# Second-table rows on TensorE behind the heads, row order, and order of loads, in a two-layer transformer step

### What does this kernel compute?

```python
def one_block(xb):
    q = (xb @ p['peer_w_q']).reshape(128, 8, 2, 128)
    s = jnp.einsum('thpd,pnd->thpn', q, p['peer_sub_keys'])
    sv, si = lax.top_k(s, 16)
    cand = sv[:, :, 0, :, None] + sv[:, :, 1, None, :]
    cid = si[:, :, 0, :, None] * 128 + si[:, :, 1, None, :]
    fv, fi = lax.top_k(cand.reshape(128, 8, 256), 16)
    eid = jnp.take_along_axis(cid.reshape(128, 8, 256), fi, -1)
    gate = jax.nn.softmax(fv, -1)
    act = jax.nn.gelu(jnp.einsum('thkd,td->thk', p['peer_u'][eid], xb))
    return jnp.einsum('thk,thkd->td', gate * act, p['peer_v'][eid])
```

### What was edited?

In the steps that attend and route, the second table's rows behind the attention heads all go to TensorE (before, every second one). Rows of the two tables alternate for any number of heads (before, in groups of 16 unless there are 8 heads). The queries and bias rows are asked for ahead of the vectors of the ended block; VectorE does four shares of rows before it waits for the bias rows; the first two pieces of the query weights are asked for when the output projection is done, not when the modulated result is. The core of the diff (every use of `on_pe(kind, k)` becomes `E.on_pe[r]`, and the 8-, 5- and 4-head steps that attend and route pass `all_from=tail_at(heads)`):

```diff
-def row_order(heads, turn):
+def row_order(heads):
...
     while v:
-        order += u[:turn] + v[:turn]
-        u, v = u[turn:], v[turn:]
+        order += u[:1] + v[:1]
+        u, v = u[1:], v[1:]
     return order
 
-def on_pe(kind, k):
-    return kind == "v" and k % BY_PE == 0
...
-        self.order = row_order(heads, 1 if heads == PH else TOPK)
+        self.order = row_order(heads)
-        self.by_dve, self.by_pe = [], []
+        self.by_dve, self.by_pe, self.on_pe = [], [], []
+        self.diags = [0] * heads
         d = p = 0
-        for kind, _, k in self.order:
-            if on_pe(kind, k):
+        for r, (kind, h, k) in enumerate(self.order):
+            self.on_pe.append(kind == "v" and (k % BY_PE == 0 or r >= self.target(all_from)))
+            if self.on_pe[r]:
                 p += 1
+                self.diags[h] = p
...
+def tail_at(heads):
+    return 3 * H * SHARES[heads][0]
...
                         if h >= 2:
-                            dve.wait_ge(diag_done, (h - 1) * TOPK // BY_PE)
+                            dve.wait_ge(diag_done, E.diags[h - 2])
...
+            OPENING = 4
...
                 @block.sync
                 def _(sp):
-                    experts_sync(sp, E)
...
                         lay(band[:, :], a["c_band"][:, ds(NLAT * P - b * P, lat)], x_loaded)
+                    experts_sync(sp, E)
...
+                    sp.wait_ge(y_done, 1)
+                    for c in range(Q_BUFS):
+                        queries_in(c)
                     sp.wait_ge(xnew_done, 1)
+                    lay(skT, a["skT"][L, :, :, :], piece_in[Q_PIECES])
                     sp.dma_start(of_block(x_dram, b), xs[:, :]).then_inc(stored, 16)
-
-                    sp.wait_ge(x2_done, 1)
-                    for c in range(Q_PIECES):
-                        if c >= Q_BUFS:
-
-                            sp.wait_ge(q_done, c - Q_BUFS + 1)
-                        lay(w_q[c].rearrange("p k n -> p (k n)"), a["w_q"][L, c, :, :], piece_in[c])
-                        if c == 0:
-                            lay(skT, a["skT"][L, :, :, :], piece_in[Q_PIECES])
+                    for c in range(Q_BUFS, Q_PIECES):
+                        sp.wait_ge(q_done, c - Q_BUFS + 1)
+                        queries_in(c)
...
+                    rows(OPENING)
                     if not context:
                         dve.wait_ge(x_loaded, 32)
                     negate_max(0)
```

More of the change, by code:

```diff
@@ L80, in row_order, with __init__ @@
     while v:
-        order += u[:turn] + v[:turn]
-        u, v = u[turn:], v[turn:]
-    return order
-def on_pe(kind, k):
-    return kind == "v" and k % BY_PE == 0
+        order += u[:1] + v[:1]
+        u, v = u[1:], v[1:]
+    return order
 class Experts:
-    def __init__(self, layer, block, first, heads, begin=False, end=False, ended=None, slots=RING, landings=None):
+    def __init__(self, layer, block, first, heads, begin=False, end=False, ended=None, slots=RING, landings=None, all_from=256):
         self.layer, self.block, self.first, self.heads = layer, block, first, heads
         self.begin, self.end, self.ended = begin, end, ended
-        self.order = row_order(heads, 1 if heads == PH else TOPK)
-        self.by_dve, self.by_pe = [], []
+        self.order = row_order(heads)
+        self.by_dve, self.by_pe, self.on_pe = [], [], []
+        self.diags = [0] * heads
         d = p = 0
-        for kind, _, k in self.order:
-            if on_pe(kind, k):
+        for r, (kind, h, k) in enumerate(self.order):
+            self.on_pe.append(kind == "v" and (k % BY_PE == 0 or r >= self.target(all_from)))
+            if self.on_pe[r]:
                 p += 1
+                self.diags[h] = p
             else:
@@ L492, in gather_until @@
                     if r >= E.slots:
-                        q = E.order[r - E.slots]
-                        if on_pe(q[0], q[2]):
+                        if E.on_pe[r - E.slots]:
                             pool.wait_ge(used_pe, E.by_pe[r - E.slots])
@@ L536, in rows @@
                         act.activation(gel[:, h % 2, :], dots[:, h % 2, :], ACT.Gelu_apprx_tanh).then_inc(gelu_sel, 1)
-                    if on_pe(kind, k):
+                    if E.on_pe[r]:
                         n = at[1]
@@ L595, in rows @@
                         dve.wait_ge(w_ready, h + 1)
-                    if not on_pe(kind, k):
+                    if not E.on_pe[r]:
                         dve.wait_ge(gath[r % E.slots], E.landed(r))
@@ L1126, in _, with queries_in @@
                     lay(xs[:, :], of_block(x_in[L], b), loaded2)
+                    def queries_in(c):
+                        lay(w_q[c].rearrange("p k n -> p (k n)"), a["w_q"][L, c, :, :], piece_in[c])
+                    sp.wait_ge(y_done, 1)
+                    for c in range(Q_BUFS):
+                        queries_in(c)
                     sp.wait_ge(xnew_done, 1)
+                    lay(skT, a["skT"][L, :, :, :], piece_in[Q_PIECES])
                     sp.dma_start(of_block(x_dram, b), xs[:, :]).then_inc(stored, 16)
-                    sp.wait_ge(x2_done, 1)
-                    for c in range(Q_PIECES):
-                        if c >= Q_BUFS:
-                            sp.wait_ge(q_done, c - Q_BUFS + 1)
-                        lay(w_q[c].rearrange("p k n -> p (k n)"), a["w_q"][L, c, :, :], piece_in[c])
-                        if c == 0:
-                            lay(skT, a["skT"][L, :, :, :], piece_in[Q_PIECES])
+                    for c in range(Q_BUFS, Q_PIECES):
+                        sp.wait_ge(q_done, c - Q_BUFS + 1)
+                        queries_in(c)
                     experts_sync_end(sp, E)
@@ L1519, in build @@
                 step_input(L, b, False, False, Experts(L, 0, b - 1, 1, landings=landings))
-            step_attend_route(L, 1, False, True, Experts(L, 0, NLAT, PH - NLAT, slots=DEEP, landings=landings))
-            step_attend_route(L, 2, False, False, Experts(L, 1, 0, PH, begin=True, ended=0, slots=DEEP, landings=landings))
+            step_attend_route(L, 1, False, True, Experts(L, 0, NLAT, PH - NLAT, slots=DEEP, all_from=tail_at(PH - NLAT), landings=landings))
+            step_attend_route(L, 2, False, False, Experts(L, 1, 0, PH, begin=True, ended=0, slots=DEEP, all_from=tail_at(PH), landings=landings))
             for b in range(2, LAST):
-                step_attend_route(L, b + 1, False, False, Experts(L, b, 0, PH, begin=True, ended=b - 1, slots=DEEP, landings=landings))
+                step_attend_route(L, b + 1, False, False, Experts(L, b, 0, PH, begin=True, ended=b - 1, slots=DEEP, all_from=tail_at(PH), landings=landings))
             if L + 1 < DEPTH:
@@ L1526, in build @@
                 step_input(L + 1, 0, True, True, Experts(L, LAST, 2, 1, landings=landings))
-                step_attend_route(L + 1, 0, True, True, Experts(L, LAST, 3, PH - 3, end=True, slots=DEEP, landings=landings))
+                step_attend_route(L + 1, 0, True, True, Experts(L, LAST, 3, PH - 3, end=True, slots=DEEP, all_from=tail_at(PH - 3), landings=landings))
             else:
```

### What does the profiler show before the change?

The page is one execution under the profiler, slowest core; times in us unless marked ns, Lnnn a source line. Parts: engine busy times, 40 slices in busy tenths (PEclk is TensorE's granted clock), DMA queues, the critical chain, the costliest instruction groups (busy, mean ns, idle before and its releaser), DMA issues. The chain is left out here.

```text
span 5053.8 us, 34944 instructions
## 1 busy us (share of the span) xinstructions
PE 2979.7 (59%) x9560; PEld 1574.9 (31%) x9560; DVE 3487.5 (69%) x7207; ACT 637.6 (13%) x1587; POOL 2853.1 (56%) x2857
## 2 busy tenths in 40 slices
PE   7647765466366456656555677645654653655454
PEld 1333343234133223412232334423332331332111
DVE  1265576787787968763668556578796877879775
ACT  0101121120021011100110011102101201211000
POOL 1126644476567657653654565446765765775775
PEclk8778867688678778878777787777786886887676
DMA  8457788799899999988897868869998998998998
GB/s 330 167 204 251 242 324 321 291 377 402 301 404 383 335 369 377 378 337 350 341 369 255 302 243 322 312 213 408 369 358 349 378 389 310 397 382 307 387 406 332
DMA packets 431201, 1676.99 MB, mean 332 GB/s; under 512 B 52160, under 2 KB 60416, under 8 KB 418928
## 3 DMA queue, kind: packets, MB, share of 16 engines
q0 software_dynamic: 370528, 1353.39, 70.7%
q1 hardware_dynamic: 60480, 321.37, 16.2%
HBM read 1653.47 MB, written 27.39 MB: 333 GB/s over the span
## 5 line engine op out<-in xcount | busy, mean ns | idle before, releaser
L569 PE MATMUL ps<-ring,diag 128*128 128x512 f32 x1456 | 844.8, 725 | 721.0 <-ACT diag L543 657.3
L499 POOL DMA_INDIRECT ring<-in_peer_u,eid_s x728 | 784.3, 1077 | 488.7 <-DVE dots L601 239.0
L499 POOL DMA_INDIRECT ring<-in_peer_v,eid_s x728 | 754.2, 1036 | 525.3 <-PE ps L569 241.5
L601 DVE CUSTOM_DVE_ANT_0 W<-W,ps 128x1024 f32<-128x1024 f32 x552 | 660.4, 1215 | 117.7 <-DMA W<-in_peer_u,eid_s 114.5
L569 PE MATMUL ps<-W,diag 128*128 128x512 f32 x1104 | 596.5, 677 | 243.1 <-DMA W<-in_peer_v,eid_s 150.9
L601 DVE CUSTOM_DVE_ANT_0 ring<-ring,ps 128x1024 f32<-128x1024 f32 x552 | 660.1, 1216 | 107.5 <-DMA ring<-in_peer_u,eid_s 103.6
L499 POOL DMA_INDIRECT W<-in_peer_v,eid_s x552 | 558.2, 1011 | 256.8 <-issue 129.8
L499 POOL DMA_INDIRECT W<-in_peer_u,eid_s x552 | 568.2, 1029 | 219.8 <-issue 125.8
L569 PEld LDWEIGHTS ps<-ring,diag 128*128 128x128 f32 x1456 | 317.0, 231 | 1151.4 <-issue 998.6
L611 DVE SCALAR_TENSOR_TENSOR acc<-ring,wsel,acc 128x1024 f32<-128x1024 f32 x364 | 474.5, 1304 | 76.0 <-DMA ring<-in_peer_v,eid_s 44.0
L611 DVE SCALAR_TENSOR_TENSOR acc<-W,wsel,acc 128x1024 f32<-128x1024 f32 x276 | 354.9, 1286 | 44.8 <-DMA W<-in_peer_v,eid_s 21.4
(11 more groups left out here) (223 smaller groups left out, 3294.9 us busy)
## 6 DMA issues: line engine op xcount, KB each, us to landing
W<-in_w_q SPq DMA_DIRECT2D x40, 2048.0 KB
W<-in_w_ada SPq DMA_DIRECT2D x24, 2048.0 KB
W<-in_w_out SPq DMA_DIRECT2D x10, 4096.0 KB, 31.1
W<-in_w_in SPq DMA_DIRECT2D x16, 2048.0 KB, 10.9
ring<-in_peer_u,eid_s POOLq DMA_INDIRECT x728, 8.5
ring<-in_peer_v,eid_s POOLq DMA_INDIRECT x728, 6.5
toep<-mod_rows SPq DMA_DIRECT2D x20, 512.0 KB, 8.9
aux<-mod_rows SPq DMA_DIRECT2D x19, 512.0 KB, 10.8
```

The lines of the kernel that those rows point to most:

```text
L499: pool.indirect_dma_start(slot(E, r), None, a["peer_u"] if kind == "u" else a["peer_v"], bass.IndirectOffsetOnAxis(ap=eid_s[:, h % 4, k:k ...
L569: last = pe.matmul(acc_ps[:, c * 512:(c + 1) * 512], diag[:, (E.by_pe[r] - 1) % DIAGS, :], slot(E, r)[:, c * 512:(c + 1) * 512], start=Fal ...
L601: dve.tensor_tensor_reduce(out=slot(E, r), in0=slot(E, r), in1=x2, scale=1.0, scalar=0.0, op0=ALU.mult, op1=ALU.add, accum_out=dots[:, h % ...
```

### What were the times without the change?

| what | before |
|---|---|
| median of three runs | 5068.12 us (5062.05 to 5071.48) |
| the profiled execution | 5055.66 us, span 5053.8 us |
| VectorE (DVE) busy | 3487.5 us, 69% |
| TensorE (PE) busy | 2979.7 us, 59% |
| GpSimd (POOL) busy | 2853.1 us, 56% |
| ScalarE (ACT) busy | 637.6 us, 13% |
| moved by DMA | 1676.99 MB, mean 332 GB/s |
| mean granted TensorE clock | 0.773 of full |

### What happened to the run time?

The kernel now needs 0.63% less time.

| | before | changed |
|---|---|---|
| median | 5067.74 us (5058.61 to 5071.48) | 5031.44 us (5027.1 to 5046.71) |
| ratio | | 0.9937, 95% interval 0.9921 to 0.9952 |
| the profiled execution's span | 5053.8 us | 5031.9 us |

The change is faster, by some 32 us going by the ratio (the two medians are 36 us apart), a fifth of the 161 us that were forecast.

A forecast was written before the change was run, and what follows sets the result against it. Expert rows were taken as bound by DMA or VectorE, with only spare DMA recoverable. Gains of 6 x 20 + 25 + 30 + 16 = 191 us, less 30 us, gave 4,907 us, range 4,830 to 4,990.

The forecast's parts named there:

- the end of a step: Rows at a step's end that TensorE alone takes at 1.45 us against 1.25 us of DMA, plus colliding transfers: 30 us off.
- the gain in the routing: Routing behind the heads: 15 us gained in each of six 8-head steps, 25 in the 5-head, 15 in each 4-head step.
- The cost of a row on TensorE: Each second-table row moved behind the heads costs TensorE two matmuls of 0.725 us.
- VectorE would be relieved: Behind the heads, 331 second-table rows leave VectorE at 1.304 us each, freeing 432 us.
- the DMA would run at 405 GB/s: In an 8-head step, some 80 us of routing move 26 MB, needing 65 us at 405 GB/s: 15 us gained.
- The loads: Earlier query weights fill slack ahead of the norm, 5 us per 8-head step; the shorter band wait gives 16 us in all.
- The order of rows: The new row order in steps of few heads was counted as nothing.
- The way to the other side: ScalarE's scaled diagonals free slots late; each of nine steps loses 5 us, kernel ends at 5,113 us; slower given 0.04.

### Why was the prediction wrong?

The main cause of the small gain: the last 16 expert rows of a step, all of the second table, went to TensorE alone, 26.7 us of busy time in a window of 27.9 us with VectorE, GpSimd and the DMA all but idle, where before TensorE's half took 14.0 us beside VectorE's. With only these 16 rows split between the engines again the kernel took 4938.8 us (ratio to the kernel before 0.9758) instead of 5031.4 us (0.9937), and with only these 16 moved in the kernel before it took 5152.6 us (1.0188). So the end costs 91 to 95 us, and three quarters of what the rest of the change gains, 122 us, go into it.

The forecast missed by 129 us, and two of its terms carry this: the end of a step was taken at 30 us and cost 91, and the gain in the routing was taken at 145 us and came to 65. The first is shown by experiment with its mechanism. Of the second the size is shown; why it was so small is only in part.

Point by point (a difference of two ratios is turned into us with 5060 us):

- **The end of a step: a term of 30 us that measured 91.** The prediction saw that TensorE alone would take rows there and took off 30 us for this and for colliding transfers, by setting 1.45 us a row on TensorE against 1.25 us of DMA. Both halves are wrong. In that stretch the transfers are over, so the comparison is with the two engines sharing 16 rows, not with the DMA. And a row costs 28.2 / 16 = 1.76 us there (26.74 us by the busy time of the window, 1.67 us a row), at the full granted clock, 1.00.
- **The cost of a row on TensorE was misread.** 0.725 us is the mean of a matmul record, and the prediction counted two to a row. The kernel before has 2560 such records (1456 + 1104) for 640 diagonals: four a row. Their spans overlap (1456 times 0.725 us would be 1056 us, and the busy time of that group is 844.8 us), so the busy time is the one to divide: (844.8 + 596.5) / 640 = 2.25 us a row before, at a mean granted clock of 0.773, and 2.04 us after, at 0.830. In the end window 32 records of 512 columns took 13.90 us, 0.434 us each at the 2.4 GHz level; 512 cycles of that level would be 0.213 us, so a record takes some two cycles a column and a matmul of the program, with two records, some four. The Trainium skill, page "FP8 and Floating Point Precision", section "TensorE Precision Notes", says that true FP32 takes four passes through the array; the trace agrees.
- **VectorE would be relieved and the routing would gain: right in kind, less than half in size, and the larger miss in us.** VectorE's work fell by 408 us (432 forecast). The routing terms summed to 145 us (15 us in each of six 8-head steps, 25 us in the 5-head step, 15 us in each of two 4-head steps). The rows ahead of the last 16 gave 65 us: with the new order and loads but no more rows on TensorE than before the kernel took 5002.1 us (0.9887), with these rows added and the last 16 split 4938.8 us (0.9758). In the traces that is 7.1 us in an 8-head step and 7.3 us in the 5-head one. The step that failed is that the DMA would run at 405 GB/s once VectorE had room. In the last 98 us of the 8-head step ahead of its final gather it ran at 358 GB/s with these rows on TensorE and 322 GB/s without, and VectorE, which keeps the routing's own work, was still busy for 86 of the 98 us. TensorE's program is in order, and its rows stand between the projections and scores that the routing waits for: over the kernel, VectorE's wait for the sub-key scores rose from 143.5 us without TensorE's rows to 263.7 us with them. That this wait takes the missing part was not tried by itself, and so that cause stays open.
- **The loads, 46 us forecast (30 for the query weights, 16 for the bias rows): near in the sum, not where it fell.** Order and loads together took 0.9887, the order alone 0.9964, a difference of 39 us; with the rows on TensorE the same loads brought 1.0001 to 0.9937, 32 us. In the traces it is 3.3 us in an 8-head period, where 7 us were forecast, and 17 us in the three other periods, where 4 us were.
- **The order of rows, counted as nothing without a reason: missed.** Alone it gave 18 us; 12.6 us of it can be seen in the period with the 5-head step, 582.7 to 570.0 us. It is also what makes TensorE's rows bearable in steps of few heads: without it they brought the kernel to 1.0155, with it to 1.0001.
- **The way to the other side, diagonals from ScalarE coming late, did not occur.** TensorE's waits for diagonals fell from 749.4 to 461.9 us; ScalarE waited more for TensorE instead (288.5 to 666.1 us).

With the measured terms 18 + 39 + 65 - 91 gives 31 us. This is no second proof: each term is the difference between two neighbours in one row of kernels from the one before to the changed one, so the sum must come out at the measured 32 us. What is measured apart from that row is the end alone in the kernel before (95 us beside 91) and the loads with TensorE's rows in place (32 us beside 39).

### What carries over to other kernels?

When work is moved from a busy engine to an idle one, look at the last stretch of each stage by itself: work that both engines could finish side by side should stay split there, whatever the balance ahead of it. Where slots hold everything left, as the 16 slots did here, the cost is rows times the time of the engine that has them, and no transfer hides it. Take an engine's cost per piece of work from busy time over pieces, with the pieces counted by another group (here the diagonals), since one instruction of the program may leave several overlapping records; and order rows so that neighbours go to different engines. Price a gain from a relieved engine by the transfer rate that the stretch can reach with its other work still in it, not by the best rate seen elsewhere.

### What did the runs show of the hardware?

- TensorE's mean granted clock rose with its load, from 0.773 to 0.830 of full; the busy time per row fell from 2.25 to 2.04 us. In the routing windows it went from 0.79 and 0.70 to 0.91 and 0.87. The prediction had left this out, and it offset a part of the added work.
- With all second-table rows behind the heads on TensorE and the last 16 split, the DMA ran at 391 to 406 GB/s through the first 300 us of the step, where the kernel before had 393, 373 and 398 GB/s in the same three parts. From the kernel with the split end, the 8-head step in four parts from its id copy:

```profile
4144.83:4244.83 100.00, 45.22 (x144) 25.86 (x144) 69.98 (x124) 17.78 (x42) 60.50 (x65) 0.68 1.00 398
4244.83:4344.83 100.00, 67.35 (x213) 36.27 (x214) 79.30 (x153) 24.71 (x62) 74.71 (x76) 0.83 1.00 391
4344.83:4444.83 100.00, 81.35 (x290) 44.70 (x289) 52.89 (x122) 14.17 (x36) 60.24 (x66) 0.93 1.01 406
4444.83:4542.83 98.00, 77.25 (x280) 43.19 (x279) 86.26 (x254) 15.66 (x42) 61.67 (x65) 0.92 0.95 358
```

Only the last part and the 14 us behind it have room left in the transfers.
